# Input projection read in single chunks, eight consecutive rows for each partition, jobs in another order

## The diff under test

`w_in` is laid out as (p k) and no longer (k p): partition p holds rows 8p to 8p+7 of the matrix, so block k of the contraction is every eighth row. The tokens follow: their transposes take every eighth column of `xs`, and g_mix is loaded by a DMA of its own into `gmix` in the same order, so that splitting the tokens no longer waits for `cols1`; the transpose that makes `cols1` comes behind the first two jobs. Only the chunks of w_o, w_down, w_ple and w_ple_gate are still loaded in pairs; those of w_in, and of w_oc, w_oa and w_om, are loaded one by one. The order of jobs within each group of four becomes 0, 2, 1, 3, the convolution's jobs alternate cc and cx, and the gates and w_o follow the new order. The products and the sums of each output are the same ones, added in another order.

```diff
@@ -36,30 +36,37 @@
 BIG = 1e30
 COL_A, COL_AF, COL_M, COL_MI, COL_MF, COL_MO, COL_C, COL_G = 0, 1536, 1544, 3080, 3084, 3088, 3600, 5136
 BA, BM, BO, BC, BG = 0, 12, 24, 28, 40
-GMIX, GFFN, GPLE, GFIN, GMH, WSC = 64, 72, 80, 88, 96, 100
-ROWS1, ROWS2 = 112, 4 * FT
-
-
-JOBS = [("a", j) for j in range(12)]
+GFFN, GPLE, GFIN, GMH, WSC = 64, 72, 80, 88, 92
+ROWS1, ROWS2 = 104, 4 * FT
+
+
+def apart(n):
+
+    return [4 * (j // 4) + (0, 2, 1, 3)[j % 4] for j in range(n)]
+
+
+TILES = apart(KD)
+PLACE = [TILES.index(i) for i in range(KD)]
+JOBS = [("a", j) for j in apart(12)]
 for g in range(2):
-    JOBS += [(kind, 2 * g + e) for kind in ("cc", "cx", "cb") for e in range(2)]
+    JOBS += [("cc", 2 * g), ("cx", 2 * g), ("cc", 2 * g + 1), ("cx", 2 * g + 1), ("cb", 2 * g), ("cb", 2 * g + 1)]
 JC = 12
 JMC = len(JOBS)
 for g in range(KD // 2):
-    JOBS += [(kind, 2 * g + e) for kind in ("gc", "oc") for e in range(2)]
+    JOBS += [(kind, TILES[2 * g + e]) for kind in ("gc", "oc") for e in range(2)]
 JM = len(JOBS)
-JOBS += [("m", j) for j in range(12)]
+JOBS += [("m", j) for j in apart(12)]
 JMA = len(JOBS)
 for g in range(KD // 2):
-    JOBS += [(kind, 2 * g + e) for kind in ("ga", "oa") for e in range(2)]
+    JOBS += [(kind, TILES[2 * g + e]) for kind in ("ga", "oa") for e in range(2)]
 JO = len(JOBS)
-JOBS += [("o", j) for j in range(WT)]
+JOBS += [("o", j) for j in apart(WT)]
 JMM = len(JOBS)
-JOBS += [("gm", 0), ("gm", 1)]
+JOBS += [("gm", TILES[0]), ("gm", TILES[1])]
 for g in range(KD // 2):
     if g < KD // 2 - 1:
-        JOBS += [("gm", 2 * g + 2), ("gm", 2 * g + 3)]
-    JOBS += [("om", 2 * g), ("om", 2 * g + 1)]
+        JOBS += [("gm", TILES[2 * g + 2]), ("gm", TILES[2 * g + 3])]
+    JOBS += [("om", TILES[2 * g]), ("om", TILES[2 * g + 1])]
 JWO = len(JOBS)
 JOBS += [("wo", i) for i in range(KD)]
 JF = len(JOBS)
@@ -82,7 +89,7 @@
 def paired(c):
 
     c -= c % 2
-    return JOBS[c][0] == JOBS[c + 1][0] and JOBS[c][1] + 1 == JOBS[c + 1][1]
+    return JOBS[c][0] in ("wo", "down", "emb", "pg") and JOBS[c][0] == JOBS[c + 1][0] and JOBS[c][1] + 1 == JOBS[c + 1][1]
 
 
 
...
@@ -424,7 +433,7 @@
             sem(n) for n in ("fconv_done", "yr_ready", "fsig_done", "hid_ready", "flast_done", "flast_copied", "xple_ready", "yt_ready", "ytr_done"))
         ytr_copied = [sem("ytr_copied0"), sem("ytr_copied1")]
 
-        w_in = d["w_in"][0].rearrange("(k p) n -> p k n", p=P)
+        w_in = d["w_in"][0].rearrange("(p k) n -> p k n", p=P)
 
         def rows_of(mat):
             return mat.rearrange("(k p) n -> p k n", p=P)
@@ -470,7 +479,8 @@
 
             def load(c):
                 if not paired(c):
-                    sp.wait_ge(gemm_done, c - 3)
+                    if c >= 4:
+                        sp.wait_ge(gemm_done, c - 3)
                     sp.dma_start(of_chunk(raw, c), weights(c, P)).then_inc(w_landed[c % 4], 16)
                 if c >= 4:
                     sp.wait_ge(gemm_done, c - 2)
...
@@ -720,6 +730,7 @@
         @block.scalar
         def _(act):
             act.dma_start(cst[:, 0:P], d["cst"][:, 0:P]).then_inc(ident_in, 16)
+            act.dma_start(gmix[:], d["g_mix"][0].rearrange("(p k) -> p k", p=P)).then_inc(gmix_in, 16)
             act.wait_ge(consts_ready, 4)
             for b in range(TB):
 
...
@@ -768,17 +779,17 @@
                 elif kind == "o":
                     biased(c, sig_o[:, i, :], BO + i, ACT.Tanh, 0.5)
                 elif kind == "gc":
-                    if i >= 2:
-                        evicted(act, AT_JOB[("oc", i - 2)])
-                    biased(c, gateC[:, i % 2, :], BG + 2 * KD + i, ACT.Tanh, 0.5)
+                    if PLACE[i] >= 2:
+                        evicted(act, AT_JOB[("oc", TILES[PLACE[i] - 2])])
+                    biased(c, gateC[:, PLACE[i] % 2, :], BG + 2 * KD + i, ACT.Tanh, 0.5)
...
@@ -953,10 +964,10 @@
 
             hi(0)
             hi(1)
-            act.wait_ge(cols_ready, 1)
+            act.wait_ge(gmix_in, 16)
             for k in range(KD):
                 s = 4 + 2 * (k % 2)
-                gain = cols1[:, GMIX + k:GMIX + k + 1]
+                gain = gmix[:, k:k + 1]
                 act.wait_ge(xt_done, k + 1)
                 act.activation(a_hi[:, k, 0:TP], psum[:, s, :], ACT.Copy, scale=gain)
                 act.activation(a_hi[:, k, TP:T], psum[:, s + 1, 0:TS], ACT.Copy, scale=gain).then_inc(ahi_ready, 1)
...
@@ -987,6 +998,8 @@
                     act.activation(s_f[:], y_f[:], ACT.Tanh, scale=0.5).then_inc(fsig_done, 1)
                 else:
                     hi(c + 2)
+                    if c == 0:
+                        act.wait_ge(cols_ready, 1)
                     out_of(c)
                 if steps:
                     step(steps[-1])
@@ -1019,8 +1032,6 @@
         def _(pe):
 
             pe.wait_ge(ident_in, 16)
-            pe.wait_ge(rows_in, 16 * 11)
-            pe.transpose(psum[:, 0, 0:ROWS1], rows1[0:ROWS1, :], ident[0:ROWS1, 0:ROWS1]).then_inc(cols_done, 1)
             pe.wait_ge(xn_ready, TB)
 
             def token_columns(k):
@@ -1028,12 +1039,11 @@
                 if k >= 2:
                     pe.wait_ge(a_ready, k - 1)
                 for b in range(QB):
-                    pe.transpose(psum[:, s, b * P:(b + 1) * P], xs[:, b, k * P:(k + 1) * P], ident)
-                pe.transpose(psum[:, s + 1, 0:TS], xs[0:TS, QB, k * P:(k + 1) * P], ident[0:TS, 0:TS]).then_inc(xt_done, 1)
+                    pe.transpose(psum[:, s, b * P:(b + 1) * P], xs[:, b, k:D:KD], ident)
+                pe.transpose(psum[:, s + 1, 0:TS], xs[0:TS, QB, k:D:KD], ident[0:TS, 0:TS]).then_inc(xt_done, 1)
 
             token_columns(0)
             token_columns(1)
-            pe.wait_ge(cols_ready, 1)
             pe.wait_ge(consts_ready, 4)
 
             def mean_square(number):
@@ -1059,12 +1069,12 @@
                     pe.wait_ge(hi_ready, c + 1)
                     if c >= 2:
                         evicted(pe, c - 2)
-                    if kind == "oa" and i == 0:
+                    if kind == "oa" and i == TILES[0]:
                         pe.wait_ge(o_lo, WT)
                         pe.wait_ge(so_lo, NBATCH)
-                    if kind == "oc" and i == 0:
+                    if kind == "oc" and i == TILES[0]:
                         pe.wait_ge(yc_ready, WT)
-                    if kind == "om" and i == 0:
+                    if kind == "om" and i == TILES[0]:
                         pe.wait_ge(ym_ready, 2)
                     if kind == "emb" and i == 0:
                         pe.wait_ge(p_ready, PT)
@@ -1081,25 +1091,25 @@
                 if a:
                     last.then_inc(gemm_done, 1)
 
-            def pair_by_tile(c, arrived, each, then=None):
+            def pair_by_tile(c, arrived, each, then=None, order=tuple(range(KD))):
 
                 xhi, xlo = operands(c)
                 for e in range(2):
                     pe.wait_ge(lo_ready, c + e + 1)
                     if c:
                         evicted(pe, c + e - 2)
-                for k in range(KD):
-                    pe.wait_ge(arrived, each(k))
+                for n, k in enumerate(order):
+                    pe.wait_ge(arrived, each(n))
                     for e in range(2):
                         for a in range(2):
                             dst, cols = acc((c + e) % 2)[:, a, :], slice(a * HALF, (a + 1) * HALF)
-                            pe.matmul(dst, w_hi[:, (c + e) % 2, k, :], xhi[:, k, cols], start=(k == 0), stop=False)
+                            pe.matmul(dst, w_hi[:, (c + e) % 2, k, :], xhi[:, k, cols], start=(n == 0), stop=False)
                             pe.matmul(dst, w_hi[:, (c + e) % 2, k, :], xlo[:, k, cols], start=False, stop=False)
-                            last = pe.matmul(dst, of_chunk(w_lo, c + e)[:, k, :], xhi[:, k, cols], start=False, stop=(k == KD - 1))
-                        if k == KD - 1:
+                            last = pe.matmul(dst, of_chunk(w_lo, c + e)[:, k, :], xhi[:, k, cols], start=False, stop=(n == KD - 1))
+                        if n == KD - 1:
                             last.then_inc(gemm_done, 1)
                     if then:
-                        then(k)
+                        then(n)
 
             def forget_rows():
 
@@ -1399,6 +1409,8 @@
 
             pair_by_tile(0, a_ready, lambda k: k + 1, lambda k: token_columns(k + 2) if k + 2 < KD else None)
 
+            pe.wait_ge(rows_in, 16 * 10)
+            pe.transpose(psum[:, 7, 0:ROWS1], rows1[0:ROWS1, :], ident[0:ROWS1, 0:ROWS1]).then_inc(cols_done, 1)
             pe.wait_ge(cst_in, 48)
             pe.transpose(psum[:, 6, 0:ROWS2], rows2[0:ROWS2, :], ident[0:ROWS2, 0:ROWS2]).then_inc(cols_done, 1)
             pe.wait_ge(ws_ready, 1)
@@ -1413,7 +1425,7 @@
             for c_ in range(2, NJ):
                 steps = STEP_OF.get(c_, ())
                 if c_ == JWO:
-                    pair_by_tile(c_, mg_ready, lambda k: k + 1)
```

(42 more changed lines are left out.)

## The program it belongs to

```python
def _layer(x, pe, prm, past):
    h = _rmsnorm(x, g_mix)
    z = h @ w_in + b_in
    (aq, ak, av, af, mq, mk, mv, mi, mf, mo, cb, cc, cx, ga, gm, gc) = _split_cols(z)
    ...
    ya = _fox_prompt(aq, ak, av, a_logf)
    ...
    hm, c1, n1, m1 = _mlstm(mq, mk, mv, mi.astype(f32), m_logf, c0, n0, m0, chunk)
    hm = _rmsnorm(hm, g_mhead.reshape(M_HEADS, M_HEAD_DIM)).reshape(nb, t, M_WIDTH).astype(x.dtype)
    ym = jax.nn.sigmoid(mo) * hm
    uc, conv1 = _causal_dwconv(cc * cx, conv0, w_sconv)
    yc = (cb * uc) @ w_oc
    merged = (jax.nn.sigmoid(ga) * (ya @ w_oa) + jax.nn.sigmoid(gm) * (ym @ w_om)
              + jax.nn.sigmoid(gc) * yc)
    x = x + merged @ w_o
    h2 = _rmsnorm(x, g_ffn)
    ua, ub = jnp.split(h2 @ w_up, 2, axis=-1)
    uac, ffn1 = _causal_dwconv(ua, ffn0, w_fconv)
    x = x + (jax.nn.silu(uac + b_fconv) * ub) @ w_down
    gate = jax.nn.sigmoid(_rmsnorm(x, g_ple) @ w_ple_gate)
    x = x + gate * (pe @ w_ple)
```

## The kernel as it stood

| | |
|---|---|
| time, median of 3 runs | 1436.98 us (1435.38 to 1437.98) |
| profiled execution | 1444.95 us, span of the trace 1443.2 us |
| TensorE busy | 1332.8 us, 92% of the span |
| VectorE, GpSimd, ScalarE busy | 590.9, 539.8, 411.8 us |
| mean granted TensorE clock | 0.957 of full speed |
| moved by DMA | 118.47 MB, 82 GB/s over the span |

### One profiled run, no edit

One profiled execution on the slowest core, in us unless ns is written; L12 is line 12 of the kernel. 1 busy time (PEld: TensorE's weight loads), 2 busy tenths in 40 slices (PEclk: granted clock), 3 DMA queues, 4 the chain that ended last, 5 costly groups with the idle time before them and its releaser, 6 DMA issues.

```text
span 1443.2 us, 21580 instructions
## 1 busy us (share of the span) xinstructions
PE 1332.8 (92%) x9073; PEld 1211.7 (84%) x9073; DVE 590.9 (41%) x916; ACT 411.8 (29%) x660; POOL 539.8 (37%) x316
## 2 busy tenths in 40 slices
PE   3999999988899999799995989999999999999896
PEld 3998777767678778787895989899999999999796
DVE  3100446320100203157364145587724773273366
ACT  4233433322223232322431223322211211113422
POOL 5332445424122222222341326455544554355530
PEclk9998999998999997799998899999999999999999
DMA  5444622234655632313434323222133222213212
GB/s 159 55 74 54 125 59 45 45 44 103 133 130 154 141 72 44 45 44 56 114 89 77 78 74 111 63 85 87 60 103 88 75 88 73 89 52 95 74 59 72
DMA packets 134903, 118.47 MB, mean 82 GB/s; under 512 B 9492, under 2 KB 123492, under 8 KB 134644
## 3 DMA queue, kind: packets, MB, share of 16 engines
q1 hardware_dynamic: 133846, 115.80, 34.4%
q0 software_dynamic: 816, 1.22, 0.3%
q10 hardware_dynamic: 144, 0.07, 0.0%
HBM read 109.72 MB, written 7.35 MB: 81 GB/s over the span
## 4 chain that ended last, share of the span: by engine, by line
PE 75%; DMA 11%; DVE 7%; ACT 3%; POOL 2%; issue 2%; SPq 1%; DVEq 0%; ACTq 0%; POOLq 0%
PE psum L1075 20%; PE psum L1076 19%; PE psum L1080 19%; DMA raw<-in_w_in 9%; PE psum L1096 1%; PE psum L1148 1%; PE psum L1166 1%; POOL w_lo L607 1%; PE psum L1098 1%; PE psum L1097 1%; PE psum L1191 1%; DVE sq L1489 1%; PE psum L1240 1%; ACT w_hi L751 1%; PE psum L1200 1%
## 5 line engine op out<-in xcount | busy, mean ns | idle before, releaser
L607 POOL TENSOR_TENSOR w_lo<-raw,w_hi 128x1024 fp32r<-128x1024 f32 (+3 forms) x180 | 400.0, 2226 | 757.8 <-ACT w_hi L751 756.4
L1075 PE MATMUL psum<-a_hi,w_hi 128*128 128x288 f32 x1760 | 500.9, 309 | 17.8 <-ACT w_hi L751 13.0
L1076 PE MATMUL psum<-a_lo,w_hi 128*128 128x288 f32 x1760 | 486.9, 301 | 0.0
L1075 PEld LDWEIGHTS psum<-a_hi,w_hi 128*128 128x128 f32 x1760 | 342.2, 194 | 44.9 <-issue 25.7
L1076 PEld LDWEIGHTS psum<-a_lo,w_hi 128*128 128x128 f32 x1760 | 342.6, 195 | 2.1 <-issue 1.8
L751 ACT ACTIVATE w_hi<-raw 128x1024 fp32r<-128x1024 f32 (+3 forms) x180 | 172.7, 961 | 595.8 <-PE psum L1080 394.0
L1080 PE MATMUL psum<-a_hi,w_lo 128*128 128x288 f32 x1760 | 270.7, 296 | 0.1
L1080 PEld LDWEIGHTS psum<-a_hi,w_lo 128*128 128x128 f32 x1760 | 247.8, 189 | 0.3 <-POOL w_lo L607 0.3
L1075 PE MATMUL psum<-hid_hi,w_hi 128*128 128x288 f32 x352 | 95.6, 298 | 2.1 <-ACT w_hi L751 2.1
L1076 PE MATMUL psum<-hid_lo,w_hi 128*128 128x288 f32 x352 | 95.4, 296 | 0.0
L1779 DVE TENSOR_TENSOR xT<-psum,xT 128x576 f32<-128x576 f32 x32 | 24.2, 757 | 127.4 <-PE psum L1080 114.5
(11 more groups left out here) (415 smaller groups left out, 1874.2 us busy)
## 6 DMA issues: line engine op xcount, KB each, us to landing
raw<-in_w_in SPq DMA_DIRECT2D x32, 1024.0 KB, 9.9
raw<-in_w_up SPq DMA_DIRECT2D x44, 512.0 KB, 3.8
kp<-in_cache_k SPq DMA_DIRECT2D x32, 256.0 KB, 5.4
vp<-in_cache_v SPq DMA_DIRECT2D x32, 256.0 KB, 4.3
raw<-in_w_down SPq DMA_DIRECT2D x8, 1024.0 KB, 5.1
xs<-in_x_prompt SPq DMA_DIRECT2D x8, 512.0 KB, 10.0
raw<-in_w_o SPq DMA_DIRECT2D x4, 1024.0 KB, 5.3
raw<-in_w_ple_gate SPq DMA_DIRECT2D x4, 1024.0 KB, 5.0
```

The costliest lines, as they stand in the source:

```text
L607: pool.tensor_tensor(of_chunk(w_lo, c), of_chunk(raw, c), w_hi[:, c % 2, 0:kt, :].bitcast(F32), ALU.subtract).then_inc(lo_ready, 1)
L1075: pe.matmul(dst, w_hi[:, slot, k, :], xhi[:, at_tile[k], cols], start=(k == 0), stop=False)
L1076: pe.matmul(dst, w_hi[:, slot, k, :], xlo[:, at_tile[k], cols], start=False, stop=False)
```

## A guess before measuring

The prediction took TensorE to bound the kernel almost everywhere. It summed 2.1 (start) + 10 (weight waits) + 1 (clock) = 13 us off 1436.98, about 1424 us, 8 times in 10 between 1408 and 1440.

## Measured

New time over old: 0.9663, so faster.

The changed kernel takes 1387.6 us (median of 4, 1386.5 to 1393.8), the kernel before 1437.5 us in the same comparison (median of 4). The ratio is 0.9663 with a 95% interval of 0.9632 to 0.9694: 49.9 us less, by the interval 44 to 53 us.

A forecast was written before the change was run, and what follows sets the result against it.

The forecast's parts named there:

- The direction: Whole kernel: faster with chance 0.72, within 0.2% 0.11, slower 0.17.
- even chunks start one job earlier: Weight loads: the even chunk may start one job earlier, since its slot alone must be free; no separate size given.
- The step that failed: ScalarE's 147.9 us wait for loads is mostly hidden behind TensorE; 13.0 us reached TensorE, about 10 expected to go.
- The clock: Stretch of gm and om jobs: clock back from 0.91 to 0.94 would give 3.8 us, of which 1 counted.
- The layout as the reason: Weight loads: how w_in is read costs, 9.9 us a pair against 5.1 for w_down; each partition now reads eight consecutive rows.
- The size of the loads: Weight loads: size is not what costs; the change makes each load half as large, with no gain priced separately.
- The start: Before the first projection matmul: bias rows leave its path, GpSimd's second split ends last at 24.00, 2.1 us gained.
- The other side: w_in loads: 512 B packets make halves take nearly 9.9 us, another 10.4 us kind of wait, about 1447 us; slower 0.17.

## Looking back

### Why the time fell by 50 us where 13 were forecast

The change took 49.9 us off (1387.6 us in place of 1437.5). The main cause is the lead of the even chunks, that is, the time between the issue of their load and the moment at which ScalarE wants to split them, in the stages with short jobs (those of w_oc, w_oa and w_om, whose contraction is 512 and not 1024). A pair of chunks could be loaded only when both its slots in `raw` were free, and then ScalarE wanted the even chunk after one more job. A short job with the steps of attention or mLSTM woven in took 3 to 10 us in the changed kernel (from one split of ScalarE to the next), a pair of w_in, behind the start, 8 to 15.6 in the kernel before. Loaded singly, each chunk goes into its own slot and the even one has two jobs, as the odd one always had. With the single loads alone, in the kernel before, the kernel took 1390.7 us. With all of the change but the even chunks issued at the old point it took 1437.2 us (the kernel before beside it: 1439.0). With only the 10 even chunks behind short jobs issued at the old point it took 1432.9 (before: 1438.3), though those ten loads took as long as in the changed kernel (104.4 and 103.7 us in all).

- **The direction, and that even chunks start one job earlier.** The prediction said so, and it was right. It was one of three parts of its argument and got no price of its own.
- **The step that failed.** The prediction said that of ScalarE's 147.9 us of waiting for these loads "most of that is hidden behind TensorE", and counted only the 13.0 us that TensorE waited for weights, 10 of them as gain. That part came as said (3.4 us are left). But ScalarE's work stands in one queue: while it waits for weights, the exponentials and copies of attention and of the mLSTM wait behind it, and TensorE's idle time is put down to those. At 322.31 us of the kernel before, TensorE's gap of 5.49 us carries the name of the attention copy, and ScalarE had stood 9.95 us at a weight chunk just before; at 608.75 it is 8.44 us under the name of an mLSTM copy, behind 11.98 us at a chunk. Both gaps are gone in the changed kernel, and both came back (4.69 and 7.68 us) when only the ten chunks were issued late. In the three stages with short jobs TensorE's idle time fell by 14.5, 11.5 and 9.6 us, 35.6 in all. What the wait list gives as `ACT w_hi` was the smaller part of it.
- **The clock, counted in one stage alone.** The prediction counted 1 us, for the stretch of the w_om jobs, and there the busy time did fall by only 1.7. It left out the other two stages with short jobs, where it counted no gaps either. In the three TensorE is busy 20.4 us less (9.1, of which some 2 by where the stretch was cut, 9.6 and 1.7), and their granted clock rose from 0.92, 0.89 and 0.89 to 1.00, 0.96 and 0.95. After the gaps of 5.49 and 8.44 us it ran 4.5 and 4.3 us at 0.50, that is 1.2 GHz. Part of it is given back elsewhere: over the whole kernel the busy time fell by 13.3 us.
- **The layout as the reason.** The prediction read 9.9 us for a pair of w_in against 5.1 for a pair of w_down as a fault of how w_in is read, and expected eight rows for each partition to help. That the size is not what costs is borne out: pairs of w_o and w_ple_gate, just as large, took 5.3 and 5.0 us. What in the reading of w_in costs, no run separates. With the old layout put back the changed kernel took 1389.4 us, and with the layout and start kept but pairs put back 1436.3, a ratio of 0.9978 whose interval (0.9947 to 1.0009) holds 1. What the layout is worth cannot be told from zero.
- **The size of the loads.** Halving by itself brought nothing: single loads with the old lead gave 1437.2 us. The Trainium skill, page "DMA: Bandwidth & Descriptors", section "Measured (HBM→SBUF, 128 partitions, SWDGE, issued from GpSimd)", advises batches of 1 MiB or more for at least 75% of peak. In direction the trace agrees as to the rate of one load: a 1 MiB pair went at 106 GB/s (1.05 MB in 9.9 us), a half at 62 (0.52 MB in 8.5 us). In level it does not: the table of that section has 341 GB/s for 1 MB. The kernel with the worse rate is the faster one, because it was short of lead and not of bandwidth.
- **The start.** 2.1 us forecast, 3.5 in the traces: the first chunk, alone in its DMA, was split at 14.38 and not at 18.22, so GpSimd ended its second split at 22.37 and not at 24.00. The forecast was right in what it took off the path; it held the landing of the weights fixed. What these 3.5 us are worth in the kernel's time lies within the scatter (1390.7 us with the old start against 1387.6).
- **The other side.** Slower through smaller packets, 1447 us: a single chunk did take nearly as long as a pair (8.5 against 9.9 us), as that sentence had it, but two are in flight at once and the even one has a job more, so no loss came of it.

Still open: how much the lead of the other 32 even chunks is worth. Issued late, they gave 1397.5 us, 10 more than the changed kernel by the medians and 5 by the ratios (0.9699 against 0.9663), and the intervals overlap. With the ten chunks at 45 and 43 us, the two parts come to 55 or 48 us, so whether they simply add to the 49.9 cannot be told.

### What to carry to other kernels

A wait of an in-order engine is priced by what stands behind it in its queue, not by what the bottleneck engine says that it waited for. Look at the engine's next instructions and at who waits for them, and add the stretch at the lower clock that follows a gap.

A ring of buffers that is filled in pairs gives the first of a pair one step less of lead; count the lead in time, in the stage with the shortest steps, against the slowest load and not the median one.

### What the runs showed of the hardware

Eight of the 64 chunks of w_in are slow, the same ones in both layouts: those whose first column lies at 512, 520 or 528 past a multiple of 1024 (512, 1544, 2568, 3600, 4624, 5648, 6672, 7696). For the one at 7696 the DMA issued at 288.45 us in the changed kernel, and the pair issued at 305.84 in the kernel before, took:

```profile
raw<-in_w_in SPq DMA_DIRECT2D x1, 512.0 KB, 13.6
```

```profile
raw<-in_w_in SPq DMA_DIRECT2D x1, 1024.0 KB, 14.4
```

Over all eight it is 13.3 to 16.2 us in the changed kernel. Of the other 56, 45 took 5.0 to 9.9 us, the first four of the kernel 10.8 to 14.7, four in flight beside a slow one 12.2 to 15.4 (five others beside one 7.8 to 8.6), and three 10.8 to 12.0. The pairs that hold slow ones took 13.6 to 15.6 us, the others 8.1 to 11.3, but for the first two of the kernel (14.8 and 17.6). With the old layout in the changed kernel the eight are slow as well (12.9 to 16.0). So this follows the columns, not the order of rows nor the size of the load. A row of w_in is 32,832 bytes. The Trainium skill, page "DMA: Bandwidth & Descriptors", section "Latency and other measured facts", tells of lower rates at row pitches of large powers of two, 2 MiB and more; that is not this case, and no run here changed the pitch. The cause stays open.
